# Which engine adds up the down projection's outputs, and in what order it does so

## The chip, the cores and the metric

The kernel runs on one core of a Trainium2 chip. The metric is the device time of one execution in microseconds (us), the median of several. An execution is also recorded by the hardware profiler; instruction times below are from that one, counted from the start of its span. Engines: TensorE (PE, matrix products), VectorE (DVE), ScalarE (ACT), GpSimd (POOL) and SyncE (SP, which issues most DMAs).

## The reference

One inference step of a decoder layer for 512 prompt tokens and 8 sample tokens (520 together), model width 2048, in float32: a mixer of a linear recurrence and gated DeltaNet heads, cross-attention to a memory, and SwiGLU, each between two RMS norms and added to the residual. The change touches only the end of SwiGLU:

```python
def swiglu(xn, p):
    return (jax.nn.silu(xn @ p['ffn_w_gate']) * (xn @ p['ffn_w_up'])) @ p['ffn_w_down']
...
    f = swiglu(rmsnorm(x, p['norm_ffn_pre']), p)
    x = x + rmsnorm(f, p['norm_ffn_post'])
```

The hidden width is 5632, so `ffn_w_down` is 5632 x 2048.

## The kernel before

**Precision.** Each float32 operand is split in two: a rounded high part (ScalarE copies to `w_hi`, `set_high`) and the rest (VectorE subtracts into `w_lo`, `set_low`). Three matmuls stand for one product: high x high, high x low, low x high.

**Fewer products.** Blocks of 2 x 2 are multiplied with seven products instead of eight (the Strassen-Winograd form). The tokens are two halves of 260. Each pair of hidden chunks (128 rows each) has a *set* of seven right-hand operands (`set_high`, `set_low`, pair number `kp`, 22 pairs, 8 slots in SBUF); each weight block has sums and differences that GpSimd makes (`down_sum`, three additions a slab). A product's result stands in one of seven PSUM banks, and VectorE's *combination* (`combine`, four additions, first lines 2989, 2992, 2995, 2998) joins the seven into four output blocks in `prods`. Its first addition needs ScalarE's copy of bank 0 (`first_product`, the *first copy*, line 1869).

**Order of the down projection.** The 44 hidden chunks are cut into four *parts* of 8, 12, 12 and 12 (`PARTS`). In each part the 16 output chunks are done in 8 *units* of two chunks (`UNITS`, 32 in all, `w`). A unit takes 2 weight *slabs* in the first part and 3 in the others: 88 slabs, counted here from 0 (in the code `n` is 176 more). A slab is 42 matmuls on TensorE: seven products, two pairs, three matmuls each. The bank order is that of the products; TensorE may write bank 1 for the next unit only after the combination's first addition of the last one (`pe.wait_ge(sem("combined"), 4 * n - 3)`), and it starts a slab only after the slab's split (`w_low`).

**The split of a slab** (`down_high` on ScalarE, `down_low` on VectorE) goes back and forth: ScalarE copies the raw blocks (line 1921) and then half of the sums into PSUM (1910, the *bank copy*), VectorE takes the rest of that half (3055, a *split piece*), ScalarE copies all sums (1926) and the other half (1910), VectorE takes the raw blocks' rest (3063) and the other half (3055). While TensorE works on slab n, the engines split slab n + 2. The bank copy of slab n waits for VectorE to be done with slab n - 1.

**Accumulating.** A unit's four blocks in `prods` are added to `ffn_out`. In the first part ScalarE copies them (`copy_out`, line 1952), in the two middle parts GpSimd adds them (`add_out` on `pool`, line 1054), in the last part VectorE does (`add_out` on `dve`, line 3085), after which ScalarE squares and weighs the chunks (`square_out`, 1965 and 1970) and GpSimd sums the squares (`add_square`, 1063). The next combination waits for `out_taken`.

**Set pairs.** The pairs 4 to 21 are loaded from HBM and split during the down projection at slabs written in `SET_AT` (`set_load` on ScalarE's queue; `set_high_down`, line 1941, copies; `set_low_down`, line 3071, subtracts). Pairs 4 to 7 are split at slabs 4, 6, 8, 10; 8 and 9 at slab 16; 10 at 27; 11 at 30; 12 and 13 at 39; 14 and 15 at 40; 16 at 51; 17 at 54; 18 and 19 at 63; 20 and 21 at 64. Slabs 27, 30, 39, 51, 54 and 63 are the last of their unit.

**Order on each engine** is the order of the loops, written by hand. For slab n, ScalarE: first pair's copy; in a unit's last slab the first copy; second pair's copy; split of slab n + 2; then in a unit's first slab `copy_out` or `square_out` of the unit before. VectorE: first pair's subtraction; if there are pairs, or in the last part, the unit's combination (in its last slab); second pair; split of slab n + 2; otherwise the combination here; in the last part the addition.

Of the kernel before, what the change touches and what calls it, by code (L numbers as in the profile page):

```python
# [61 lines left out]
def build(nc, i, o):  # L62
# [15 lines left out]
    FF = i["ffn_w_up"].shape[2] // P  # L78
# [16 lines left out]
    with ExitStack() as ctx:  # L95
# [35 lines left out]
        def sem(name):  # L131
            name = IN_SEQUENCE.get(name, (name, 0))[0]
            if name not in sems:
                sems[name] = ctx.enter_context(nc.semaphore(name))
            return sems[name]
# [24 lines left out]
        def at(name, shape, dt, offset):  # L160
            return nc.alloc_sbuf_tensor_at(name, shape, dt, offset=offset)
# [160 lines left out]
        prods = at("prods", [P, 7, HALF], F32, CONV + 4 * TB)  # L322
# [43 lines left out]
        ffn_out = at("ffn_out", [P, NC, T], F32, FFN_OUT)  # L366
# [158 lines left out]
        PARTS = [(0, 8), (8, 12), (20, 12), (32, 12)]  # L525
        assert sum(n for _, n in PARTS) == FF and all(n % KS == 0 for _, n in PARTS)
        UNITS = []
        n = UP
# [8 lines left out]
        def used_at(kp):  # L537

            p = next(p for p, (c0, cn) in enumerate(PARTS) if c0 <= 2 * kp < c0 + cn)
            return PART_SLAB[p] + (kp - PARTS[p][0] // 2) // 2  # L540

        def slot_free(kp):

            if kp < KP:
                return UP - 4 + kp // 2 + 1
            p = next(p for p, (c0, cn) in enumerate(PARTS) if c0 <= 2 * (kp - KP) < c0 + cn)
            return used_at(kp - KP) + (DB - 1) * (PARTS[p][1] // KS) + 1

        def set_load_at(kp):

            p = next(p for p, (c0, cn) in enumerate(PARTS) if c0 <= 2 * kp < c0 + cn)
            first = PARTS[p][0] // 2
            if p == 1 and kp < KP:
                return PART_SLAB[0] + 4 + 2 * (kp - first)
            if p > 1 and kp < first + 2:
                return PART_SLAB[p - 1] + 11 + 3 * (kp - first)
            return slot_free(kp) + 1

        SET_AT = {}
# [2 lines left out]
        assert all(n + 1 <= used_at(kp) for n, kps in SET_AT.items() for kp in kps)  # L562
        assert all(set_load_at(kp) > slot_free(kp) for kp in range(4, HP)) and sorted(SET_AT) == list(SET_AT)

        def down_tile(n):

            d = (n - UP) % 3
            return d if d < 2 else 3 if n == UP + 2 else 5

        def down_raw(n):  # L570

            return raw[(n - UP) % 3]

        def down_loaded(n):

            return sem(f"raw_loaded{(n - UP) % 3}"), 32 * (UP // 4 + (n - UP) // 3 + 1)

        def sums_of(n):

            return (w_sums if type(n) is not int or n < UP + 2 else down_sums)[n % 2]  # L580

        def ffn_chunk(c):

            return c ^ 1
# [184 lines left out]
        def _(pool):  # L769
# [34 lines left out]
            for k, l in enumerate(LEVELS):  # L804
                r = 1 << l
                odd = blocks_mask[:, k].rearrange("p (q o r) -> p q o r", o=2, r=r)[:, :, 1, :]
                n = P // (2 * r)
# [238 lines left out]
                pool.wait_ge(sem("down_summed"), done + 2)  # L1046
                pool.tensor_tensor(t[:, 3], raw_[:, :, 3], t[:, 2], ALU.subtract).then_inc(sem("down_summed"), 1)  # L1047

            def add_out(w):

                p, v, _, _ = UNITS[w]
                f = ffn_out[:, 2 * v:2 * v + 2].rearrange("p c (h t) -> p (c h) t", h=2)
                pool.wait_ge(sem("combined"), 4 * (FF + w) + 4)
                pool.tensor_tensor(f, f, prods[:, 0:4], ALU.add).then_inc(sem("out_taken"), 1)  # L1054

            def add_square(c):

                pool.wait_ge(sem("out_squared"), c + 1)
                if c == 0:
                    pool.tensor_copy(out_ssum[:], out_sq[:, 0]).then_inc(sem("out_added"), 1)  # L1060
                else:
                    pool.wait_ge(sem("out_added"), c)
                    pool.tensor_tensor(out_ssum[:], out_ssum[:], out_sq[:, c % 2], ALU.add).then_inc(sem("out_added"), 1)
# [6 lines left out]
            for w, (p, v, n0, ns) in enumerate(UNITS):  # L1070
                for n in range(n0, n0 + ns):
                    if n + 2 < END:
                        down_sum(n + 2)
                    if n == UP + 1:
                        hidden_sums(HP - 1)
                    if n == n0 and w:
                        if UNITS[w - 1][0] in (1, 2):
                            add_out(w - 1)
                        elif UNITS[w - 1][0] == 3:
                            for c in (2 * v - 2, 2 * v - 1):  # L1080
                                add_square(c)

# [139 lines left out]
        def _(act):  # L1222
# [351 lines left out]
            for n in range(TT - 1):  # L1574
# [10 lines left out]
                if n == TT - 2:  # L1585
                    act.wait_ge(*after("o_ms", 1))
                    v = [t[:].rearrange("p (h n) -> p h n", n=TT)[:, :, 0:TT - 1] for t in (o_root, o_ms)]
# [125 lines left out]
            for h in range(XH_):  # L1713
# [10 lines left out]
                for t in range(TT):  # L1724
                    n = h * DC + t
# [57 lines left out]
            for p in range(SLABS):  # L1783
# [11 lines left out]
                if p > ADD0 and (p - ADD0) % 2 and (p - ADD0) // 2 < KP:  # L1795
                    kp = (p - ADD0) // 2
# [115 lines left out]
            def down_high(n):  # L1912

                k = down_tile(n)
                act.wait_ge(*down_loaded(n))
                act.wait_ge(sem("w_used"), n - (3 if n < UP + 2 else 2))
                if n == UP + 5:
                    for h in range(2):
                        act.wait_ge(sem(f"h_stored{h}"), 16 * HP)
                    act.wait_ge(sem("h_sums_stored"), 32 * HP)  # L1920
                act.activation(w_hi[k][:, 0:6].rearrange("p (a b) c -> p a (b c)", a=2), down_raw(n)[:, :, 1:4].rearrange("p a b c -> p a (b c)"),
                               ACT.Copy).then_inc(sem("w_high"), 1)
                act.wait_ge(sem("down_summed"), 3 * (n - UP) + 1)
                high_sums(n, 0)
                act.wait_ge(sem("down_summed"), 3 * (n - UP) + 3)
                act.activation(w_hi[k][:, 6:14], sums_of(n)[:].rearrange("p s a c -> p (s a) c"), ACT.Copy).then_inc(sem("w_high"), 1)
                high_sums(n, 1)
# [58 lines left out]
            for w, (p, v, n0, ns) in enumerate(UNITS):  # L1986
                for n in range(n0, n0 + ns):
                    for kp in range(4, HP):
                        if set_load_at(kp) == n + 1:
                            set_load(kp)  # L1990
                    kps = SET_AT.get(n + 1, [])
                    for kp in kps[:1]:
                        set_high_down(kp)
                    if n == n0 + ns - 1:
                        first_product(FF + w)
                    for kp in kps[1:]:
                        set_high_down(kp)
                    if n + 2 < END:
                        down_high(n + 2)
                    if n == n0 and w and UNITS[w - 1][0] == 0:  # L2000
                        copy_out(w - 1)
                    if n == n0 and w and UNITS[w - 1][0] == len(PARTS) - 1:
                        square_out(w - 1)
# [13 lines left out]
        def _(dve):  # L2017
# [763 lines left out]
            for h in range(XH_):  # L2781
# [8 lines left out]
                for t in range(TT):  # L2790
                    n = h * DC + t
# [266 lines left out]
            def down_low(n):  # L3058

                k = down_tile(n)  # L3060
                dve.wait_ge(sem("w_high"), 2 * n + 1)
                low_sums(n, 0).then_inc(sem("sums_low"), 1)
                dve.tensor_tensor(w_lo[k][:, 0:6].rearrange("p (a b) c -> p a (b c)", a=2), down_raw(n)[:, :, 1:4].rearrange("p a b c -> p a (b c)"),
                                  w_hi[k][:, 0:6].bitcast(F32).rearrange("p (a b) c -> p a (b c)", a=2), ALU.subtract)
                dve.wait_ge(sem("w_high"), 2 * n + 2)
                low_sums(n, 1).then_inc(sem("w_low"), 1)

            def set_low_down(kp):

                dve.wait_ge(sem("h_high"), kp + 1)  # L3070
                dve.tensor_tensor(set_low[:, kp % KP], set_raw[:, kp % KP], set_high[:, kp % KP].bitcast(F32),  # L3071
                                  ALU.subtract).then_inc(sem("h_split"), 1)
# [50 lines left out]
            for w, (p, v, n0, ns) in enumerate(UNITS):  # L3123
                out = down_out if w < len(UNITS) - 1 else last_out
                for n in range(n0, n0 + ns):
                    kps = SET_AT.get(n + 1, [])
                    for kp in kps[:1]:
                        set_low_down(kp)
                    early = kps or p == len(PARTS) - 1
                    if early and n == n0 + ns - 1:  # L3130
                        out(w)
                    for kp in kps[1:]:
                        set_low_down(kp)
                    if n + 2 < END:
                        down_low(n + 2)
                    if not early and n == n0 + ns - 1:
                        out(w)
                    if n == n0 + ns - 1 and w < len(UNITS) - 1 and p == len(PARTS) - 1:
                        add_out(w)

            dve.wait_ge(sem("out_added"), NC - 2)
# [4 lines left out]
            for c in (NC - 2, NC - 1):  # L3146
                n = NORM["norm_ffn_post"] + ffn_chunk(c)
# [5 lines left out]
            for a in range(Y_TILES):  # L3153
                _, t, rows, y = y_tile(a)
# [772 lines left out]
```

## Time and profile before

| | us |
|---|---|
| median of three runs | 3064.79 (3063.46 to 3065.22) |
| profiled execution | 3061.94 |
| its span | 3060.3 |
| TensorE busy | 2961.7 (97%) |
| VectorE busy | 2106.1 (69%) |
| ScalarE busy | 1441.3 (47%) |
| GpSimd busy | 679.5 (22%) |

The profile lists instructions with start, duration, line and tiles, and what ended the idle time before them. A busy engine may still wait inside its span; where it does, the waits view names who it waited for. In the part concerned GpSimd is busier than these shares say: its digit is 6 to 8 tenths in the slices from 2600 us on.

### The profile page before, as it was taken

The page shows a single profiled execution, that of the slowest core. Times are in us where ns is not written, and L with a number is a line of the kernel's source. Part 1 is how long each engine was busy: PE and PEld are TensorE (multiplying, and loading weights), DVE is VectorE, ACT ScalarE, POOL GpSimd, SP SyncE. Part 2 cuts the span into 40 slices and gives each one's busy share as a digit, 9 for nine tenths or more (in the row PEclk, how much of TensorE's full clock was granted, in tenths as well). Part 3 has the DMA queues.
Part 4 walks back from the last instruction along what each step waited for, and adds up shares of the span by engine and source line. Part 5 has one row for each costly group of instructions (what it writes and reads, how often), then busy time and mean ns, then how long its engine had stood idle before and what let it go on. Part 6 is the DMA issues. An engine that isn't in the chain of part 4 may idle for free.

```text
span 3060.3 us, 60529 instructions
## 1 busy us (share of the span) xinstructions
PE 2961.7 (97%) x23609; PEld 2843.8 (93%) x23609; DVE 2106.1 (69%) x2964; ACT 1441.3 (47%) x2213; POOL 679.5 (22%) x588
## 2 busy tenths in 40 slices
PE   8999999999999999999997999999999999999999
PEld 6789999998889999987797999999999999999998
DVE  4544337454766487666367899999999997777776
ACT  5442444234365464443356443334433346756666
POOL 0000000001253000000000112222222216688874
PEclk9999999999999999999999999999999999999999
DMA  7553223322216557896765444444444445434434
GB/s 273 186 186 110 82 73 90 96 89 79 77 28 200 167 186 243 275 338 221 255 207 160 121 124 134 127 127 127 125 134 124 123 128 180 140 121 147 157 106 154
DMA packets 457729, 460.61 MB, mean 151 GB/s; under 512 B 22635, under 2 KB 421004, under 8 KB 449695
## 3 DMA queue, kind: packets, MB, share of 16 engines
q1 hardware_dynamic: 436922, 357.88, 37.4%
q0 software_dynamic: 11712, 69.55, 6.0%
q10 hardware_dynamic: 8944, 31.12, 2.8%
q8 instruction: 100, 1.64, 0.2%
q14 instruction: 51, 0.42, 0.0%
HBM read 416.00 MB, written 42.74 MB: 150 GB/s over the span
## 4 chain that ended last, share of the span: by engine, by line
PE 74%; DVE 10%; POOL 5%; issue 4%; ACT 4%; DMA 2%; ACTq 0%; DVEq 0%; SPq 0%; POOLq 0%
PE ps L3238 17%; PE ps L3647 16%; PE ps L3844 10%; PE ps L3846 9%; PE ps L3845 9%; PE ps L3235 5%; POOL down_sums L1042 2%; DVE w_lo L3055 1%; DVE w_low L2077 1%; POOL down_sums L1045 1%; POOL down_sums L1047 1%; ACT w_high L1244 1%; POOL ffn_out L1054 1%; DVE set_low L3071 1%; DMA w_raw<-in_xa_wo 1%
## 5 line engine op out<-in xcount | busy, mean ns | idle before, releaser
L3844 PE MATMUL ps<-set_high,w_hi 128*128 128x260 f32 x3584 | 1016.2, 284 | 30.8 <-DVE prods L2989 14.2
L3846 PE MATMUL ps<-set_high,w_lo 128*128 128x260 f32 x3584 | 1014.2, 283 | 0.0
L3845 PE MATMUL ps<-set_low,w_hi 128*128 128x260 f32 x3584 | 1013.9, 283 | 0.0
L2077 DVE TENSOR_TENSOR w_low<-w_raw,w_high 128x1024 fp32r<-128x1024 f32 x354 | 434.9, 1229 | 622.5 <-ACT w_high L1244 621.9
L3844 PEld LDWEIGHTS ps<-set_high,w_hi 128*128 128x128 f32 x3584 | 676.2, 189 | 36.2 <-DVE prods L2989 16.3
L1244 ACT ACTIVATE w_high<-w_raw 128x1024 fp32r<-128x1024 f32 x356 | 377.1, 1060 | 642.1 <-PE ps L3647 299.4
L3846 PEld LDWEIGHTS ps<-set_high,w_lo 128*128 128x128 f32 x3584 | 677.4, 189 | 0.0
L3845 PEld LDWEIGHTS ps<-set_low,w_hi 128*128 128x128 f32 x3584 | 675.9, 189 | 0.0
L1808 ACT ACTIVATE w_hi<-raw 128x768 fp32r<-128x768 f32 x168 | 142.3, 847 | 467.0 <-PE ps L3846 467.0
L3238 PE MATMUL ps<-x_high,w_high 128*128 128x260 f32 x1568 | 318.7, 285 | 2.7 <-DVE w_low L2077 2.5
L3238 PE MATMUL ps<-x_low,w_high 128*128 128x260 f32 x1568 | 314.4, 282 | 0.0
L3238 PE MATMUL ps<-x_high,w_low 128*128 128x260 f32 x1568 | 313.9, 281 | 0.0
L3647 PE MATMUL ps<-x_high,w_high 128*128 128x264 f32 (+1 forms) x1024 | 297.0, 290 | 7.8 <-DVE w_low L2077 7.6
L3647 PE MATMUL ps<-x_low,w_high 128*128 128x264 f32 (+1 forms) x1024 | 292.4, 286 | 0.0
L3647 PE MATMUL ps<-x_high,w_low 128*128 128x264 f32 (+1 forms) x1024 | 291.9, 285 | 0.0
L1023 POOL TENSOR_TENSOR h_sums<-h_out,h_out 128x260 f32<-128x260 f32 x22 | 91.5, 4158 | 851.0 <-DVE h_out L3023 851.0
L3238 PEld LDWEIGHTS ps<-x_high,w_high 128*128 128x128 f32 x1568 | 240.7, 188 | 9.0 <-issue 4.8
L3238 PEld LDWEIGHTS ps<-x_low,w_high 128*128 128x128 f32 x1568 | 241.5, 188 | 0.0
L3238 PEld LDWEIGHTS ps<-x_high,w_low 128*128 128x128 f32 x1568 | 241.0, 188 | 0.0
L2917 DVE TENSOR_TENSOR w_lo<-w_sums,w_hi 128x1024 fp32r<-128x1024 f32 x168 | 216.1, 1287 | 0.0
L2910 DVE TENSOR_TENSOR w_lo<-raw,w_hi 128x768 fp32r<-128x768 f32 x168 | 170.2, 1013 | 63.8 <-ACT w_hi L1808 62.1
L3647 PEld LDWEIGHTS ps<-x_high,w_high 128*128 128x128 f32 x1024 | 196.2, 192 | 19.0 <-issue 17.0
(562 smaller groups left out, 5390.6 us busy)
## 6 DMA issues: line engine op xcount, KB each, us to landing
w_raw<-in_w_in SPq DMA_DIRECT2D x96, 512.0 KB
raw<-in_ffn_w_up SPq DMA_DIRECT2D x176, 256.0 KB, 2.9
raw<-in_ffn_w_gate SPq DMA_DIRECT2D x176, 256.0 KB, 3.2
raw<-in_ffn_w_down SPq DMA_DIRECT2D x176, 256.0 KB, 3.1
w_raw<-in_w_out SPq DMA_DIRECT2D x64, 512.0 KB
w_raw<-in_xa_wq SPq DMA_DIRECT2D x64, 512.0 KB
w_raw<-in_xa_wo SPq DMA_DIRECT2D x64, 512.0 KB
set_raw<-h_mid ACTq DMA_DIRECT2D x22, 910.0 KB, 5.6
```

Of the source, the lines that this page charges most:

```text
L1023: pool.tensor_tensor(h_sums[:, 1], h_out[0][:, HALF:T], h_out[1][:, HALF:T], ALU.add).then_inc(sem("h_sums"), 1)
L1244: act.activation(w_high[:, slot], w_raw[:, (g.slab0 + jj) % RAW], ACT.Copy).then_inc(sem("w_high_ready"), 1)
L1808: act.activation(w_hi[k][:, 0:6].rearrange("p (a b) c -> p a (b c)", a=2), raw[k][:, :, 1:4].rearrange("p a b c -> p a (b c)"), ACT.Copy). ...
L2077: dve.tensor_tensor(w_low[:, slot], w_raw[:, (g.slab0 + jj) % RAW], w_high[:, slot].bitcast(F32), ALU.subtract).then_inc(sem("w_low_ready" ...
L2910: dve.tensor_tensor(lo[:, 0:6].rearrange("p (a b) c -> p a (b c)", a=2), raw[k][:, :, 1:4].rearrange("p a b c -> p a (b c)"), hi[:, 0:6].b ...
L2917: dve.tensor_tensor(lo[:, 6:14], sums[:].rearrange("p s a c -> p (s a) c"), hi[:, 6:14].bitcast(F32), ALU.subtract).then_inc(sem("w_low"), 1)
L3235: ins = pe.matmul(ps[:, b + 2 * m, 0:g.width], x[:, c, m * P:(m + 1) * P], g.slab_of(w, slot)[:, k], **flags)
L3238: ins = pe.matmul(ps[:, b + 2 * m + h, 0:HALF], wk, x[:, c, h * HALF:(h + 1) * HALF], **flags)
L3647: ins = pe.matmul(ps[:, b + m, 0:g.tokens.stop - g.tokens.start], w[:, slot, k, m * P:(m + 1) * P], x[:, c0 + k, g.tokens], start=c0 + k = ...
L3844: pe.matmul(ps[:, bank, 0:HALF], high, set_high[:, kp, x], start=s + half == 0, stop=False)
L3845: pe.matmul(ps[:, bank, 0:HALF], high, set_low[:, kp, x], start=False, stop=False)
L3846: ins = pe.matmul(ps[:, bank, 0:HALF], low, set_high[:, kp, x], start=False, stop=s == len(tiles) - 1 and half == 1)
```

## The change

GpSimd's `add_out` is gone; VectorE adds for all parts but the first (`p` instead of `p == len(PARTS) - 1`). The pairs of a slab are sorted in two: `spare(n)` are those whose load comes later than the slot's freeing requires by more than one slab, `urgent(n)` the others. By the tables above, spare are 4, 5, 6, 7, 10, 11, 16 and 17; urgent are 8, 9, 12 to 15 and 18 to 21. Urgent pairs keep their places. Spare ones are copied and subtracted after the split of slab n + 2. The combination comes before the split only where there are urgent pairs, no longer in the whole last part.

```diff
+        def spare(n):
+            return [kp for kp in SET_AT.get(n, []) if set_load_at(kp) > slot_free(kp) + 1]
+        def urgent(n):
+            return [kp for kp in SET_AT.get(n, []) if kp not in spare(n)]
...
-            def add_out(w):                      # GpSimd
-                p, v, _, _ = UNITS[w]
-                f = ffn_out[:, 2 * v:2 * v + 2].rearrange("p c (h t) -> p (c h) t", h=2)
-                pool.wait_ge(sem("combined"), 4 * (FF + w) + 4)
-                pool.tensor_tensor(f, f, prods[:, 0:4], ALU.add).then_inc(sem("out_taken"), 1)
...
                     if n == n0 and w:            # GpSimd
-                        if UNITS[w - 1][0] in (1, 2):
-                            add_out(w - 1)
-                        elif UNITS[w - 1][0] == 3:
+                        if UNITS[w - 1][0] == 3:
...
-                    kps = SET_AT.get(n + 1, [])  # ScalarE
+                    kps = urgent(n + 1)
                     for kp in kps[:1]:
                         set_high_down(kp)
...
                     if n + 2 < END:
                         down_high(n + 2)
+                    for kp in spare(n + 1):
+                        set_high_down(kp)
...
-                    kps = SET_AT.get(n + 1, [])  # VectorE
+                    kps = urgent(n + 1)
                     for kp in kps[:1]:
                         set_low_down(kp)
-                    early = kps or p == len(PARTS) - 1
+                    early = kps
                     if early and n == n0 + ns - 1:
                         out(w)
                     for kp in kps[1:]:
                         set_low_down(kp)
                     if n + 2 < END:
                         down_low(n + 2)
+                    for kp in spare(n + 1):
+                        set_low_down(kp)
                     if not early and n == n0 + ns - 1:
                         out(w)
-                    if n == n0 + ns - 1 and w < len(UNITS) - 1 and p == len(PARTS) - 1:
+                    if n == n0 + ns - 1 and w < len(UNITS) - 1 and p:
                         add_out(w)
```

## Rows read from the trace of the kernel before

**Rows 1.** The page's first line.

```profile
span 3060.3 us, 60529 instructions
```

**Rows 2.** TensorE's waits, 2554 to 3036.1: who for, us in all, times, longest.

```profile
PE ps L3844 <- DVE prods L2989: 14.2, 10, 2.6
PE ps L3844 <- DVE w_lo L3055: 12.8, 10, 3.1
```

**Rows 3.** Stretches: length, busy us (instructions) PE PEld DVE ACT POOL, PEclk, DMA.

```profile
2590.20:2636.40 46.20, 41.30 (x339) 40.48 (x337) 36.76 (x46) 32.77 (x44) 27.55 (x26) 1.00 0.43 142
2703.20:2738.90 35.70, 32.76 (x255) 31.96 (x254) 26.92 (x28) 21.22 (x29) 27.71 (x22) 0.95 0.33 109
2738.90:2774.10 35.20, 35.20 (x296) 35.20 (x295) 25.31 (x30) 22.08 (x31) 28.34 (x23) 1.00 0.50 177
2774.10:2789.50 15.40, 12.03 (x86) 11.62 (x84) 15.04 (x13) 9.30 (x11) 13.45 (x7) 0.89 0.34 125
2835.90:2870.70 34.80, 30.95 (x254) 30.34 (x254) 26.94 (x28) 21.20 (x29) 27.67 (x22) 1.00 0.34 111
2921.30:2928.00 6.70, 6.68 (x43) 6.68 (x44) 3.98 (x6) 4.66 (x7) 4.90 (x5) 0.75 0.50 159
2928.00:3036.10 108.10, 106.61 (x884) 105.83 (x883) 68.94 (x96) 75.91 (x114) 76.50 (x70) 1.00 0.36 123
```

**Rows 4.** ScalarE in order of time, slab 33: start, us, line, tiles [idle before].

```profile
2739.80 0.39 ACT L1869 ACTIVATE prods<-ps 128x260 f32<-128x260 f32 x1 [0.74 <-PE ps L3846]
...
2742.29 0.59 ACT L1910 ACTIVATE ps<-down_sums 128x512 fp32r<-128x512 f32 x1
```

**Rows 5.** VectorE in order of time, slabs 33 and 34.

```profile
2743.59 0.69 DVE L2989 TENSOR_TENSOR prods<-ps,prods 128x520 f32<-128x520 f32 x1
...
2745.72 0.70 DVE L2998 TENSOR_TENSOR prods<-ps,prods 128x520 f32<-128x520 f32 x1
...
2746.93 2.82 DVE L3063 TENSOR_TENSOR w_lo<-raw,w_hi 128x768 fp32r<-128x768 f32 x1
```

**Rows 6.** VectorE in order of time, slabs 75 to 78.

```profile
2973.17 0.69 DVE L2989 TENSOR_TENSOR prods<-ps,prods 128x520 f32<-128x520 f32 x1
...
2977.98 1.24 DVE L3085 TENSOR_TENSOR ffn_out<-ffn_out,prods 128x1040 f32<-128x1040 f32 x1
2979.13 0.68 DVE L3055 TENSOR_TENSOR w_lo<-down_sums,ps 128x512 fp32r<-128x512 f32 x1
2979.73 0.95 DVE L3063 TENSOR_TENSOR w_lo<-raw,w_hi 128x768 fp32r<-128x768 f32 x1
...
2989.02 0.69 DVE L2989 TENSOR_TENSOR prods<-ps,prods 128x520 f32<-128x520 f32 x1
```

**Rows 7.** ScalarE in order of time, slab 27.

```profile
2703.48 1.71 ACT L1941 ACTIVATE set_high<-set_raw 128x1820 fp32r<-128x1820 f32 x1
```

**Rows 8.** ScalarE in order of time, slab 9.

```profile
2609.37 1.06 ACT L1952 ACTIVATE ffn_out<-prods 128x1040 f32<-128x1040 f32 x1
```

**Rows 9.** VectorE in order of time, slab 27.

```profile
2705.23 2.25 DVE L3071 TENSOR_TENSOR set_low<-set_raw,set_high 128x1820 fp32r<-128x1820 f32 x1 [0.89 <-ACT set_high L1941]
```

**Rows 10.** GpSimd in order of time, slab 34.

```profile
2746.50 2.44 POOL L1054 TENSOR_TENSOR ffn_out<-ffn_out,prods 128x1040 f32<-128x1040 f32 x1 [2.00 <-DVE prods L2998]
```

**Rows 11.** VectorE in order of time, slabs 40 and 41.

```profile
2779.22 2.55 DVE L3063 TENSOR_TENSOR w_lo<-raw,w_hi 128x768 fp32r<-128x768 f32 x1
...
2782.29 5.09 DVE L3071 TENSOR_TENSOR set_low<-set_raw,set_high 128x1820 fp32r<-128x1820 f32 x2
```

**Rows 12.** GpSimd in order of time, slabs 41 and 78.

```profile
2782.51 2.96 POOL L1042 TENSOR_TENSOR down_sums<-raw 128x512 f32<-128x512 f32 x1 [1.56 <-DVE w_lo L3055]
...
2983.82 1.27 POOL L1042 TENSOR_TENSOR down_sums<-raw 128x512 f32<-128x512 f32 x1
```

**Rows 13.** ScalarE in order of time, slabs 77 and 78.

```profile
2980.39 1.15 ACT L1965 ACTIVATE out_sq<-ffn_out 128x520 f32<-128x520 f32 x2
...
2988.25 0.37 ACT L1869 ACTIVATE prods<-ps 128x260 f32<-128x260 f32 x1
```

## Prediction

> **What bounds the kernel now.** The change lies in the down projection, 88 weight slabs between 2554 and 3036 us of a 3060.3 us span [rows 1]. I read TensorE's waits there first: 14.2 us for the combination's first addition (which frees accumulator bank 1) and 12.8 us for the last piece of a weight split [rows 2]. Then the table of stretches, for where [rows 3]. Slabs 33 to 39 take 35.2 us with TensorE busy throughout: 5.03 us a slab, 0.12 a matmul, and bank 1 is wanted 6 matmuls, 0.72 us, into a unit. Against 5.03 per slab: slabs 6 to 13 of the first part (2590.2 to 2636.4) lose 6.0 us; two stretches of 6 slabs with the early-loaded set pairs 10, 11, 16 and 17 lose 10.1 together (35.7 + 34.8 - 60.4); the two slabs where the second part meets the third lose 5.3 (where the third meets the fourth the same again); slab 66 loses 1.7 without a wait, its clock granted at 0.75; the other 21 slabs of the last part lose 2.5 (108.1 - 105.6).
>
> So TensorE waits for a chain that goes ScalarE, VectorE, ScalarE for each slab, and for what is queued in it. From a unit without loss: ScalarE takes the unit's first copy at 2739.80 and the slab's second bank copy at 2742.29 [rows 4]; the last split piece follows on VectorE and the combination starts at 2743.59 [rows 5], so first copy to combination is 3.79. The combination lasts 2.83 (to 2745.72 + 0.70). A split piece lasts 0.68 (2979.13 in [rows 6]).
>
> **First part (pairs 4 to 7 moved behind the split).** They come on the first slab of a two-slab unit; today the pair's copy stands ahead of the next slab's split. Afterwards the ring that sets the pace is combination 2.83, split piece 0.68, bank copy 0.59, set copy 1.71 [rows 7], output copy 1.06 [rows 8], first copy to combination 3.79: 10.66, some 0.1 to 0.2 less because neighbours overlap at their ends, so 10.5 against 10.06 of matmuls. Four units lose 0.45 each instead of 1.5: -4.2. Bounds: -6.0 (all goes) and +2 (each set subtraction on VectorE is late by 0.5 more than today).
>
> **Pairs 10, 11, 16 and 17.** These fall on the last slab of their unit, and there the pair's VectorE subtraction, though behind the split, still stands ahead of the combination. Today copy and subtraction go first (2703.48 and 2705.23, [rows 7, 9]), then the combination; the split comes late. Afterwards: second bank copy 3.4 into the slab (2742.29 - 2738.9), set copy behind it until 5.65, then 2.25 of subtraction or a little less, the combination's first addition of 0.69 done 8.45 into the slab, where TensorE wants it at 5.03 + 0.72 = 5.75. That is 2.7 per pair, 10.8 for four, against 10.1 now: +0.7. The stall changes its name (from split to combination) and hardly its size.
> Its shape matters, though. The granted clock falls below 1 in three stretches, 0.95, 0.89 and 0.75 [rows 3], with stalls of up to 2.6 and 3.1 us around them [rows 2]; the first part's stalls of 1.5 leave 1.00. Where nothing else waited, the half-speed piece cost 1.67 (slab 66). Today those near the pairs lie under a split that is late anyway; afterwards the splits are early and nothing hides them. I take three of four: +5.0. Bounds for pairs and clock together: -1.3 (2.2 per stall, clock kept) and +10.4 (all four lose clock, and 0.75 to GpSimd).
>
> **Additions of the middle parts.** GpSimd loses an addition of 2.44 us per unit [rows 10]; VectorE gains one of 1.24 [rows 6]. While GpSimd's ran, the split's subtraction beside it took 2.82 [rows 5] where another takes 0.95 [rows 6], so VectorE has 0.6 less per unit. In most of these 16 units TensorE has no idle time to give back, as in 2738.9 to 2774.1, and the addition delays the next split by 1.2 in a slab with room for it: 0. Bounds -1 and +1.2.
> The Trainium skill ("GPSIMD Engine Reference", section "Engine selection") puts a two-input elementwise addition on VectorE, since GpSimd is about twice as slow; 2.44 against 1.24 agrees, and taken alone it speaks for a gain.
>
> **Where parts meet (slabs 40, 41 and 64, 65).** Here the addition is queued ahead of two set subtractions that the next split waits for. Gain: the split's subtraction that takes 2.55 beside GpSimd's addition [rows 11] falls to 0.95, so slab 41 starts 1.6 earlier. Loss: 1.24 of addition, and alternation with GpSimd. Today the two subtractions take 5.09 together instead of at most 4.5 [rows 9, 11], and GpSimd's sum 2.96 instead of 1.27 [rows 12]: each waits for the other's whole operation. With three VectorE operations in a row instead of two, all three GpSimd sums of the slab come between: split done about 16.0 after slab 40's start, 15.4 now, +0.6 at each place. The 4 us stall at the first should also lose clock, of which half falls on a following stall: +0.7. Sum +1.9, bounds -3.2 (no alternation) and +5.
> The Trainium skill ("SBUF — State Buffer", section "Who interferes with whom") states that a VectorE instruction with two SBUF inputs excludes a GpSimd one that reads SBUF; the 2.96 agrees. By it the move gains nothing here; by the shorter duration alone it would gain 1.2.
>
> **Last part: split two ahead, combination, addition.** Today the combination goes before the split. Ring afterwards, combination to combination: 2.83, and 0.1 for the addition's wait; 1.15 from the addition to the next split piece; 1.26 from there (2979.13) to the squares (2980.39, [rows 13]); 7.86 from the squares to the next first copy (2988.25), in which GpSimd's two square sums stand ahead of the next slab's weight sums; then 3.79, the split of one more slab, which today comes after the combination. Sum 17.0 per unit against 15.09 of matmuls and 15.85 today (2973.17 to 2989.02, [rows 6]). The lead of the first units is used up first, so I put the losses at 0.5, 1.6 and four times 1.95: 9.9 against 2.5 now, +7.4. Bounds 0 (the earlier first copy shortens the ring as much as the split lengthens it) and +13 (each GpSimd sum takes 1 us longer beside VectorE).
>
> SP's loads, GpSimd's sums and the set loads in ScalarE's queue keep their order; they wait for earlier splits, which get no later except in the last part, where they have most of a slab to spare.
>
> **Sum.** -4.2 + 0.7 + 5.0 + 0 + 1.9 + 7.4 = +10.8. The profiled execution took 3061.94, so 3072.7; the median of the runs is 2.85 above it, hence 3075.6.
>
> **Rivals.**
> *GpSimd's addition was the real holder (faster).* The late splits at the pairs and boundaries each contain a subtraction of 2.55 to 2.83 beside that addition. If that gain stays (1.6 at each boundary, no alternation), the first part gives 4.2 and the rest stands even, the sum is -7.4: 3057.4. For it: that inflated subtraction; against: the pair's subtraction ahead of the combination, and the last part's ring. It decides if that ring stays under 15.3. The selection rule cited above would have it so. Chance 0.1.
> *The last part costs little.* Its ring is no longer than now plus 0.25 a unit (+1.5), and the clock stays up at two of the four pairs: -4.2 + 0.7 + 3.3 + 1.9 + 1.5 = +3.2: 3068. For it: TensorE loses only 2.5 there now. Against: the squares' path of 7.86 has no slack. Chance 0.2.
> *Everything adds up.* All four pairs lose clock (+1.7) and GpSimd's sums stretch the last ring by 0.7 for five units (+3.5): +16, 3081. For it: a sum of 2.96 instead of 1.27 shows what meeting VectorE costs. Against: such meetings are seldom on the ring. Chance 0.15.
> That those four pairs do not get behind the combination, whatever "behind the split" suggests, is part of the forecast, whose chance is 0.55 (own range 3071 to 3079).
>
> **Chances.** Within 0.2% (6.1 us) this kernel's measurement cannot tell a change from none. Faster takes the first rival, 0.1; same the second, 0.2; slower the forecast and the third, 0.7. The range, 3061 to 3083, leaves out most of the faster rival.
>
> **What would show it.** Right: four TensorE stalls of about 2.7 us ending on the combination's first addition at slabs 28, 31, 52 and 55, with the splits there two slabs ahead; first-part stalls under 0.6; in the last part a stall of about 1.9 per unit ending on the same addition, and 17.0 between combinations. Wrong: pairs whose stall is gone, a last part at 15.1 per unit, or slab 42 starting 13.9 after slab 40 instead of 16.

## The result, and the profile after

The changed kernel took 3080.84 us (median of five, 3079.13 to 3084.06) against 3064.79 before. The ratio on record is 1.0061, 95% interval 1.005 to 1.0071 (the quotient of these two medians is 1.0052). It is slower, as forecast; the forecast of 3075.6 was 5.2 us too low. The profiled execution took 3081.66; its span, the page's first line, answers to [rows 1]:

```profile
span 3080.0 us, 60529 instructions
```

TensorE's waits over the down projection, 2560 to 3056.3 (who for, us in all, times, longest), answer to [rows 2]: 12 us more on the combination's first addition, and less on split pieces.

```profile
PE ps L3847 <- DVE prods L2990: 26.1, 13, 3.0
PE ps L3847 <- DVE w_lo L3056: 10.5, 5, 3.5
PE ps L3847 <- DVE set_low L3072: 0.8, 1, 0.8
```

The same stretches of the kernel as in [rows 3], same columns (length, busy us of PE, PEld, DVE, ACT, POOL, then PEclk and DMA):

```profile
2595.70:2637.10 41.40, 41.15 (x338) 40.41 (x337) 34.98 (x45) 32.56 (x43) 29.63 (x26) 1.00 0.45 147
2704.80:2742.80 38.00, 32.20 (x255) 31.78 (x254) 25.12 (x30) 20.74 (x28) 21.61 (x19) 0.96 0.35 110
2742.80:2778.00 35.20, 35.20 (x296) 35.20 (x295) 22.55 (x30) 21.57 (x30) 19.39 (x19) 1.00 0.49 168
2778.00:2793.60 15.60, 10.57 (x87) 10.16 (x85) 15.16 (x14) 9.36 (x12) 9.56 (x6) 0.98 0.34 130
2840.20:2878.30 38.10, 32.16 (x255) 31.74 (x254) 25.50 (x30) 20.75 (x28) 22.79 (x19) 0.96 0.35 111
2929.00:2935.70 6.70, 6.70 (x43) 6.70 (x44) 5.00 (x7) 5.14 (x8) 4.76 (x4) 0.75 0.49 159
2935.70:3056.30 120.60, 110.28 (x884) 109.03 (x884) 75.26 (x96) 75.47 (x113) 75.91 (x70) 0.97 0.33 110
```

Set against the terms of the forecast (lengths from first matmul to first matmul):

| slabs | before | after | forecast | measured |
|---|---|---|---|---|
| 6 to 13 (pairs 4 to 7) | 46.2 | 41.4 | -4.2 | -4.8 |
| 27 to 32 and 51 to 56 (pairs 10, 11, 16, 17) | 35.7 + 34.8 | 38.0 + 38.1 | +5.7 | +5.7 |
| 40 to 43 and 64 to 66 (parts meet) | 26.6 + 22.1 | 27.0 + 22.2 | +1.9 | +0.5 |
| 67 to 87 (last part) | 108.1 | 120.6 | +7.4 | +12.5 |
| the other slabs | | | 0 | +0.6 |
| sum | 481.9 | 496.4 | +10.8 | +14.5 |

The span grew by 19.7, since the stage also begins 5.7 later (2559.9, before 2554.2), in code that is the same. Over the twelve profiles of this study that start lies between 2554.2 and 2560.2 and follows no edit (2560.2 was a kernel faster than before). So 5.7 of the 19.7 is taken here as a difference between two executions and no work of the change. Stretches with the same code differ a little too: slabs 27 to 32 and 51 to 56 together took 70.5 in the kernel before, and 69.4 and 70.0 in experiments 2 and 7, which leave them as they were. A difference of 1 us in one row of one profile is therefore no finding.

**A pair's stall.** VectorE, slabs 27 and 28, and TensorE's two matmuls around the stall (start, us, line, tiles, idle before and who ended it). Both splits are done (the last piece at 2708.89, two slabs ahead); the pair's subtraction still stands ahead of the combination:

```profile
2708.89 0.68 DVE L3056 TENSOR_TENSOR w_lo<-down_sums,ps 128x512 fp32r<-128x512 f32 x1
2710.45 2.46 DVE L3072 TENSOR_TENSOR set_low<-set_raw,set_high 128x1820 fp32r<-128x1820 f32 x1 [0.89 <-ACT set_high L1940]
2712.83 0.68 DVE L2990 TENSOR_TENSOR prods<-ps,prods 128x520 f32<-128x520 f32 x1
```
```profile
2710.39 0.28 PE L3849 MATMUL ps<-set_high,w_lo 128*128 128x260 f32 x1
2713.57 0.39 PE L3847 MATMUL ps<-set_high,w_hi 128*128 128x260 f32 x1 [2.90 <-DVE prods L2990]
```

3.18 from matmul to matmul instead of 0.12: 3.06 lost. The four of them lost 3.06, 3.06, 3.13 and 3.13, and two (the first and the last) are followed by matmuls at half clock.

**The last part's ring**, one unit, on VectorE, ScalarE and GpSimd:

```profile
2969.79 0.69 DVE L2990 TENSOR_TENSOR prods<-ps,prods 128x520 f32<-128x520 f32 x1
...
2985.22 1.86 DVE L3064 TENSOR_TENSOR w_lo<-raw,w_hi 128x768 fp32r<-128x768 f32 x1
2987.01 0.67 DVE L3056 TENSOR_TENSOR w_lo<-down_sums,ps 128x512 fp32r<-128x512 f32 x1
2987.61 0.68 DVE L2990 TENSOR_TENSOR prods<-ps,prods 128x520 f32<-128x520 f32 x1
```
```profile
2975.06 1.15 ACT L1964 ACTIVATE out_sq<-ffn_out 128x520 f32<-128x520 f32 x2
...
2982.93 0.37 ACT L1868 ACTIVATE prods<-ps 128x260 f32<-128x260 f32 x1
...
2985.05 1.06 ACT L1925 ACTIVATE w_hi<-down_sums 128x1024 fp32r<-128x1024 f32 x1 [0.53 <-POOL down_sums L1055]
2986.01 0.58 ACT L1909 ACTIVATE ps<-down_sums 128x512 fp32r<-128x512 f32 x1
```
```profile
2975.76 2.76 POOL L1064 TENSOR_TENSOR out_ssum<-out_ssum,out_sq 128x520 f32<-128x520 f32 x2 [5.10 <-ACT out_sq L1964]
...
2981.37 2.00 POOL L1050 TENSOR_TENSOR down_sums<-raw 128x512 f32<-128x512 f32 x1
...
2984.27 0.74 POOL L1055 TENSOR_TENSOR down_sums<-raw,down_sums 128x256 f32<-128x256 f32 x1
2984.97 1.30 POOL L1050 TENSOR_TENSOR down_sums<-raw 128x512 f32<-128x512 f32 x1
```

Combination to combination 17.82 (2969.79 to 2987.61). To the squares 5.27 (forecast 5.34), from there to the next first copy 7.87 (7.86), from there to the combination 4.68 (3.79). GpSimd sits idle for 5.10 with the squares' sum at the head of its queue, and the weight sums that the next splits need stand behind it.

### The profile page after: what moved, and what is told of

Read it like the earlier page. It is cut to its first block, busy times and chain, and to the rows that moved or that the text cites. A ratio compares the mean times of both kernels' runs of the same rounds, so it can differ in the third digit from the quotient of the medians.

```text
span 3080.0 us, 60529 instructions
## 1 busy us (share of the span) xinstructions
PE 2972.0 (96%) x23609; PEld 2853.7 (93%) x23609; DVE 2100.0 (68%) x2980; ACT 1438.6 (47%) x2213; POOL 629.8 (20%) x572
## 4 chain that ended last, share of the span: by engine, by line
PE 80%; DVE 9%; ACT 4%; issue 3%; DMA 2%; POOL 1%; ACTq 0%; DVEq 0%; SPq 0%; POOLq 0%
PE ps L3241 17%; PE ps L3650 16%; PE ps L3847 12%; PE ps L3849 11%; PE ps L3848 11%; PE ps L3238 5%; DVE set_low L3072 1%; DVE w_low L2078 1%; DVE w_lo L3056 1%; ACT w_high L1243 1%; DMA w_raw<-in_xa_wo 1%; PE ps L3741 1%; PE ps L3717 1%; ACT set_high L1940 1%; DVE w_lo L3064 1%
```

## Experiments

Each ratio is the one on record, to the kernel before, run on the same chip beside it (medians of before 3063.25 to 3063.97; their quotients differ from it by up to 0.0006).

**1. The last part's order back** (changed kernel, the combination ahead of the split again):

```diff
-                    early = kps
+                    early = kps or p == len(PARTS) - 1
```

> The changed kernel with the last part's old order (combination, split, addition) and nothing else undone. Ring theory: the order of the last part makes the 12.5 us that its slabs 67 to 87 gained (108.1 to 120.6), so they take 108 to 109 again and the kernel 3068. Rival, mutual waiting of VectorE and GpSimd: those slabs stay slow whatever the order, 118 or more, and the kernel takes 3078 to 3081.

3068.10; ratio 1.0011 (1.0002 to 1.0021). The last part:

```profile
2935.60:3044.10 108.50, 106.65 (x884) 105.82 (x883) 70.25 (x96) 76.03 (x114) 75.97 (x70) 1.00 0.36 122
```

It is back at 108.5 [rows 3]: 12 us of the loss come from that order.

**2. That order alone** (kernel before, the reverse edit):

```diff
-                    early = kps or p == len(PARTS) - 1
+                    early = kps
```

> The kernel before with the last part's new order (split, combination, addition) alone. Ring theory: the order alone costs it, slabs 67 to 87 take 118 to 121 and the kernel 3075 to 3077. Rival, the order is harmful only together with the additions and pairs moved ahead of it: 3064 to 3067.

3078.37; ratio 1.0050 (1.0033 to 1.0067). The last part, and VectorE's combinations in it:

```profile
2927.10:3050.80 123.70, 112.01 (x884) 110.54 (x883) 75.57 (x97) 75.27 (x113) 76.81 (x71) 0.96 0.32 108
```
```profile
2962.73 0.69 DVE L2989 TENSOR_TENSOR prods<-ps,prods 128x520 f32<-128x520 f32 x1
...
2980.57 0.68 DVE L2989 TENSOR_TENSOR prods<-ps,prods 128x520 f32<-128x520 f32 x1
```

17.84 again. The order makes the long ring by itself, whoever adds in the middle parts; it costs a little more here than expected (123.7 for 118 to 121).

**3. The square sums a slab later** (changed kernel), to see whether the ring passes through GpSimd's queue:

```diff
-                    if n == n0 and w:
+                    if n == n0 + 1 and w:
                         if UNITS[w - 1][0] == 3:
```

> The changed kernel with GpSimd's two square sums put one slab later (behind the weight sums of the next slab), VectorE's order as in the change. Ring theory: the ring of the last part passes through these two sums (2.75 us), so it falls from 17 to 14.3 a unit, under the 15.1 of the matmuls; slabs 67 to 87 take 106 to 109 and the kernel 3067 to 3069. Rival, the combination is late only because it stands behind the split on VectorE: 118 or more, 3078 to 3081.

3064.81; ratio 1.0003 (0.9994 to 1.0013). The last part, and GpSimd's square sums in it:

```profile
2933.90:3040.20 106.30, 106.25 (x884) 105.83 (x883) 71.55 (x96) 73.39 (x113) 80.24 (x70) 1.00 0.37 125
```
```profile
2970.05 2.76 POOL L1064 TENSOR_TENSOR out_ssum<-out_ssum,out_sq 128x520 f32<-128x520 f32 x2 [1.27 <-ACT out_sq L1964]
```

GpSimd idles 1.27 before them instead of 5.10, having made the next weight sums meanwhile, and with VectorE's order unchanged the last part loses 0.7 instead of 15.0. So the ring was: combination, addition, the next split piece, squares, square sums, weight sums, the rest of the split, combination. Cutting it at one place takes the loss away, and the kernel came out below the expected 3067 to 3069.

**4. Pairs behind the addition** (changed kernel; VectorE's spare pairs after the combination):

```diff
-                    for kp in spare(n + 1):
-                        set_low_down(kp)
                     if not early and n == n0 + ns - 1:
                         out(w)
                     if n == n0 + ns - 1 and w < len(UNITS) - 1 and p:
                         add_out(w)
+                    for kp in spare(n + 1):
+                        set_low_down(kp)
```

> The changed kernel with VectorE's subtraction of a spare pair put behind the unit's combination and addition. Theory that the subtraction ahead of the combination is the stall: the four stalls of 3.1 at slabs 28, 31, 52 and 55 and the half clock at two of them (15.9 us in slabs 27 to 32 and 51 to 56) vanish, 60.5 for these 12 slabs, kernel 3065. Rival, ScalarE and VectorE simply have too much work in these slabs: the stall comes back at the next split, at least half of it stays, 3073 or more.

3064.90; ratio 1.0002 (0.9991 to 1.0013). The two stretches with pairs 10, 11, 16 and 17:

```profile
2702.40:2733.50 31.10, 30.50 (x255) 30.29 (x254) 24.38 (x29) 20.15 (x27) 18.18 (x17) 1.00 0.38 120
...
2831.10:2862.00 30.90, 30.34 (x254) 30.13 (x253) 24.28 (x29) 20.08 (x27) 17.97 (x16) 1.00 0.39 122
```

30.2 is the matmuls' own time (six slabs of 5.03). The 15.7 us that the changed kernel loses there are gone but for 1.6, clock included.

**5. The four pairs alone** (kernel before, pairs 10, 11, 16 and 17 behind the split, GpSimd still adding; VectorE's lines are shown, ScalarE's copies move in the same way):

```diff
+        def spare(n):
+            return [kp for kp in SET_AT.get(n, []) if kp in (10, 11, 16, 17)]
+        def urgent(n):
+            return [kp for kp in SET_AT.get(n, []) if kp not in (10, 11, 16, 17)]
...
-                    kps = SET_AT.get(n + 1, [])
+                    kps = urgent(n + 1)
...
+                    for kp in spare(n + 1):
+                        set_low_down(kp)
```

> The kernel before with pairs 10, 11, 16 and 17 alone moved behind the split, still ahead of the combination; additions stay on GpSimd. Theory that the place ahead of the combination makes a stall of 3 us by itself, whoever adds: slabs 27 to 32 and 51 to 56 take 38 to 39.5 each instead of 35.7 and 34.8, kernel 3068 to 3072. Rival, as the prediction put it, the stall only changes its name: 35 to 36.5 each, 3062 to 3066.

3069.13; ratio 1.0018 (1.0008 to 1.0028).

```profile
2703.50:2742.20 38.70, 33.69 (x254) 33.27 (x253) 28.83 (x29) 21.12 (x29) 25.99 (x23) 0.91 0.33 106
...
2839.40:2876.60 37.20, 32.16 (x255) 31.74 (x254) 27.29 (x28) 20.91 (x29) 24.57 (x21) 0.95 0.35 111
```

75.9 together (76 to 79 expected) against 70.5 before and 76.1 after: the place ahead of the combination makes these stalls without help from the moved addition.

**6. The middle additions alone** (kernel before, VectorE adds instead of GpSimd, all orders as before):

```diff
-                        if UNITS[w - 1][0] in (1, 2):
-                            add_out(w - 1)
-                        elif UNITS[w - 1][0] == 3:
+                        if UNITS[w - 1][0] == 3:
...
-                    if n == n0 + ns - 1 and w < len(UNITS) - 1 and p == len(PARTS) - 1:
+                    if n == n0 + ns - 1 and w < len(UNITS) - 1 and p:
```

> The kernel before with the middle parts' additions on VectorE and nothing else. Theory that GpSimd's addition held the split at the late pairs: the subtraction of 2.8 beside it falls to 0.95, slabs 27 to 32 and 51 to 56 take 2 to 3 us less each, slabs 33 to 39 stay at 35.2, where parts meet nothing is gained; kernel 3058 to 3060. Rival, the 1.24 us on VectorE cost as much as they free: 3063 to 3066.

3057.24; ratio 0.9980 (0.9970 to 0.9989): faster, where the prediction put 0. The two stretches, and the end of VectorE's split behind the combination of 2712.63:

```profile
2709.70:2740.70 31.00, 30.49 (x255) 30.28 (x254) 24.81 (x29) 19.93 (x27) 21.54 (x16) 1.00 0.38 121
...
2838.70:2869.00 30.30, 30.30 (x254) 30.14 (x253) 24.74 (x29) 19.82 (x27) 21.45 (x16) 1.00 0.39 123
```
```profile
2716.13 0.95 DVE L3061 TENSOR_TENSOR w_lo<-raw,w_hi 128x768 fp32r<-128x768 f32 x1
2717.00 0.68 DVE L3053 TENSOR_TENSOR w_lo<-down_sums,ps 128x512 fp32r<-128x512 f32 x1
```

The last piece starts 4.37 after the combination. In the kernel before it started 6.09 after it (2707.39 to 2713.48), because the subtraction there stood beside GpSimd's addition of 2710.30 to 2712.74:

```profile
2710.73 2.83 DVE L3063 TENSOR_TENSOR w_lo<-raw,w_hi 128x768 fp32r<-128x768 f32 x1
```

GpSimd's own queue was not the holder: after its addition it idled 1.56 for VectorE. With 0.95 in place of 2.83 the split is in time, and the stretch's first stall goes. Its second stall, 2.2 at slab 31, has one link more, which the prediction did not have. In the kernel before, ScalarE's copy of pair 11 waits there for the pair's load:

```profile
2722.47 1.72 ACT L1941 ACTIVATE set_high<-set_raw 128x1820 fp32r<-128x1820 f32 x1 [2.95 <-DMA set_raw<-h_mid]
```

The load stands behind the late split in ScalarE's queue. It was issued 3.5 us before slab 30 starts (2715.82, 2719.34); with the addition moved it is issued 5.2 before (2719.60, 2724.81), and the stall falls to 0.5. Together the stretches fall from 70.5 to 61.3, by 4.7 and 4.5 where 2 to 3 each were expected, and the kernel came out slightly below the expected 3058 to 3060. Some 2.5 of it is given back elsewhere: the whole stage is 475.2 long against 481.9.

**7. The first part's pairs alone** (kernel before, pairs 4 to 7 behind the split; the edit of experiment 5 with these conditions):

```diff
+            return [kp for kp in SET_AT.get(n, []) if kp < KP]
...
+            return [kp for kp in SET_AT.get(n, []) if kp >= KP]
```

> The kernel before with pairs 4 to 7 alone moved behind the split. Ring theory: slabs 6 to 13 take 41.5 to 42 instead of 46.2, the rest as before, kernel 3059 to 3060. Rival, the gain hangs on the other edits or is taken back in the slabs that follow: 3062 or more.

3059.25; ratio 0.9981 (0.9971 to 0.9991).

```profile
2591.50:2633.40 41.90, 41.37 (x339) 40.55 (x338) 35.57 (x45) 32.57 (x43) 29.98 (x26) 1.00 0.45 146
```

-4.3 against the 46.2 of [rows 3], forecast -4.2.

**8. The good parts together** (changed kernel with the edits of experiments 1 and 4):

```diff
-                    early = kps
+                    early = kps or p == len(PARTS) - 1
...
-                    for kp in spare(n + 1):
-                        set_low_down(kp)
...
+                    for kp in spare(n + 1):
+                        set_low_down(kp)
```

> Both of these edits. If the two costs are separate: 3080.8 - 12.5 - 15.9 = 3052, about 12 under the kernel before, of which 4.8 comes from the first part's pairs and the rest from the pairs 10, 11, 16 and 17. Rival, work that is put off comes back later: 3060 or more.

3052.86; ratio 0.9964 (0.9949 to 0.9978), as expected (3052). By the profiles the last part (108.7) and the stretches of the four pairs (61.3) take 26.8 us less than in the changed kernel, nearly all of the 28.0 between the medians.

**9. The square sums later as well** (experiment 8 with the edit of experiment 3):

```diff
-                    if n == n0 and w:
+                    if n == n0 + 1 and w:
```

> The kernel of both edits with GpSimd's square sums a slab later and the additions where they were. It parts the last kernel's gain: by the ring theory slabs 67 to 87 fall from 108.7 to 106 and nothing else moves, so slabs 40 to 43 stay at 27.2, 64 to 66 at 22.2, kernel 3049 to 3050. Rival, the 2.3 us that slabs 64 to 66 gained came from the square sums too and the late addition is worth nothing: 3046 to 3047, with 64 to 66 at 20.

3050.65; ratio 0.9957 (0.9941 to 0.9974), an interval that overlaps that of experiment 8; the gain in the last part is read from the trace. Slabs 64 to 66 (22.2 expected) and the last part:

```profile
2894.70:2917.80 23.10, 18.03 (x129) 17.62 (x128) 19.17 (x20) 13.99 (x18) 15.06 (x11) 0.85 0.39 139
2917.80:3023.40 105.60, 105.60 (x884) 105.60 (x883) 75.80 (x96) 76.01 (x114) 80.66 (x69) 1.00 0.38 126
```

**10. And the addition behind the next split where parts meet** (experiment 9, with the addition of the units that end with slabs 39 and 63 put off):

```diff
+        def late(w):
+            return UNITS[w][0] > 0 and bool(urgent(UNITS[w][2] + UNITS[w][3]))
...
-                    if n == n0 + ns - 1 and w < len(UNITS) - 1 and p:
+                    if n == n0 and w and late(w - 1):
+                        add_out(w - 1)
+                    if n == n0 + ns - 1 and w < len(UNITS) - 1 and p and not late(w):
                         add_out(w)
```

> Pairs behind combination and addition, last part in its old order, GpSimd's square sums a slab later, and where parts meet the addition put behind the next slab's split. If the ring theory holds for the old order too (15.85 less 2.75), the last part's 21 slabs take 106; the late addition takes 1.2 or more off slabs 40 to 43 and 64 to 66; against the kernel of both edits 4 to 6 less, 3047 to 3049. Rival, the addition only moves to the next wait and the last part's stall stays: 3052 to 3054.

3046.27; ratio 0.9941 (0.9924 to 0.9957), the lowest median of all and faster than both kernels; the interval overlaps that of experiment 9. Slabs 40 to 43, 64 to 66 and the last part:

```profile
2764.90:2792.40 27.50, 22.48 (x171) 21.86 (x170) 25.20 (x27) 17.68 (x23) 19.95 (x15) 0.94 0.37 129
...
2893.10:2912.90 19.80, 15.63 (x128) 15.22 (x127) 18.44 (x20) 13.76 (x18) 12.94 (x9) 1.00 0.37 133
2912.90:3018.60 105.70, 105.70 (x884) 105.70 (x883) 76.47 (x98) 76.39 (x115) 83.29 (x71) 1.00 0.39 130
```

The last part runs without a stall in both. The put-off addition took 3.3 off slabs 64 to 66, but most of that is clock: slab 66 by itself took 7.5 in experiment 9 and 5.1 here, and the stall ahead of it shrank only by 0.9. Off slabs 40 to 43 it took nothing (27.5, and 27.3 in experiment 9), where at least 1.2 was expected. TensorE's waits there say why:

```profile
2779.57 0.39 PE L3853 MATMUL ps<-set_high,w_hi 128*128 128x260 f32 x1 [2.64 <-DVE w_lo L3060]
...
2787.95 0.39 PE L3853 MATMUL ps<-set_high,w_hi 128*128 128x260 f32 x1 [0.85 <-DVE prods L2994]
```

In experiment 9 the first wait, ahead of slab 42, was 3.50, and the second was not there. VectorE now has the addition between two splits, and two of its subtractions beside GpSimd's sums take 1.45 and 2.06 instead of 0.95. The combination comes 7.65 after slab 42 starts instead of 6.00, and the 0.9 won at the first wait is lost at the second. At this place the expectation's rival, that the addition only moves to the next wait, came true.

## Why the prediction was right in direction and short in size

**First part: right** (-4.8 measured, -4.3 alone, -4.2 forecast; combinations 10.3 to 10.5 apart in the stretch, 10.5 forecast).

**Last part: the step that failed, by size.** "Sum 17.0 per unit" came out at 17.8. Of its terms, only "then 3.79" was wrong. That first copy to combination was read from a middle unit without loss, where GpSimd's 128x512 sum ended at 2742.22, just as the split's subtraction began (2742.12), so that the subtraction took 0.95 and GpSimd's next sum was the one that waited (1.37 instead of 0.74). Here it is 4.68. ScalarE's copy of the sums waits 0.53 for GpSimd's third sum, and the raw blocks' subtraction takes 1.86 beside GpSimd's next sum instead of 0.95. The subtraction ends last and would cost the 0.9 by itself; at 0.95 it would leave the last piece to the bank copy, which the wait puts off to 2986.59, only 0.42 before the measured 2987.01. So both had to be foreseen. The Trainium skill ("SBUF — State Buffer", section "Who interferes with whom") says that a VectorE operation with two SBUF inputs and a GpSimd one that reads SBUF shut each other out; the 1.86 agrees. The rest of the miss is the lead: I let the first units use it up (0.5, 1.6, four times 1.95), while the first lost 1.4 and the five others 13.6, 2.7 on average. Together 15.0 where I had 9.9. The third rival had this term nearly right ("GpSimd's sums stretch the last ring by 0.7"), and its 3081 lies closest, partly by luck, since its other half, all four pairs losing clock, did not come true.

**Pairs 10, 11, 16 and 17: right sum, wrong account.** The stalls came where they were forecast, ending on the combination's first addition, at 3.1 each instead of 2.7, partly since the first subtraction took 2.46 and not 2.25; two of four lost clock instead of three. That the sum is +5.7 as forecast is luck: the stalls cost 1.6 more and the clock 1.7 less. And "the stall changes its name (from split to combination) and hardly its size" hid two opposite effects:

| kernel | slabs 27 to 32 + 51 to 56 |
|---|---|
| before | 70.5 |
| addition moved alone | 61.3 |
| pairs moved alone | 75.9 |
| both (the changed kernel) | 76.1 |

**The middle additions: "0" failed as a term of its own.** I looked for TensorE time to give back in slabs 33 to 39, where there is none, and had the 2.82 in hand without asking what it cost at the late pairs. It cost some 9 us there, by the split and the pair's load that stands behind it (experiment 6); the 6 us that the kernel gained lie far outside the bounds of -1 and +1.2. The first rival ("GpSimd's addition was the real holder") was true of the kernel before; the pair's new place threw its gain away, and 5.7 more. The Trainium skill ("GPSIMD Engine Reference", section "Engine selection") prefers VectorE for such an addition; alone it gains, as 0.998 shows.

**Where parts meet: right in shape.** The three VectorE operations alternate with GpSimd's sums as forecast. VectorE and GpSimd, slab 41:

```profile
2784.60 1.23 DVE L3086 TENSOR_TENSOR ffn_out<-ffn_out,prods 128x1040 f32<-128x1040 f32 x1
2785.76 5.66 DVE L3072 TENSOR_TENSOR set_low<-set_raw,set_high 128x1820 fp32r<-128x1820 f32 x2
```
```profile
2787.07 2.44 POOL L1053 TENSOR_TENSOR down_sums<-raw,down_sums 128x256 f32<-128x256 f32 x1
2789.58 2.42 POOL L1055 TENSOR_TENSOR down_sums<-raw,down_sums 128x256 f32<-128x256 f32 x1
```

Two subtractions take 5.66 (5.09 in [rows 11]), and slab 42 starts 15.5 after slab 40 (16.0 forecast, 15.4 before). The 0.7 for the clock at the first place did not come either: slabs 40 to 43 show a mean clock of 0.94 in both kernels, so as much was lost there before. That makes +0.5 instead of +1.9.

**The sum.** Last part +5.1, places where parts meet -1.4, the rest nothing in sum (first part -0.6, the other slabs +0.6): the stage's 14.5 against 10.8. The other 1.5 of the 5.2 between forecast and median is within what executions differ by.

Left open: why the stage starts later in some executions, and why two of the four equal stalls lose the clock and two do not (all four did in experiments 1 and 3).

## What to carry to other kernels

Follow each in-order queue all the way round before moving work in it: an order that brings one engine's work forward can put another engine's queue (here GpSimd's square sums) on a ring that paces everything, and the remedy may be to move that other entry. Price two edits at one place together and apart, since a stall takes the latest of several causes: a gain from one is lost when the other leaves a later holder. A duration borrowed from one stretch can be too short on a ring where the engines' operations meet in another order.

## What the runs showed of the hardware

**Half clock can cost nothing.** The last part of the changed kernel, unit by unit from first matmul to first matmul (columns as above):

```profile
2967.20:2986.50 19.30, 16.86 (x128) 16.65 (x127) 12.69 (x16) 12.77 (x19) 13.51 (x14) 0.91 0.32 106
2986.50:3002.80 16.30, 15.38 (x128) 15.17 (x127) 9.67 (x14) 9.95 (x16) 10.67 (x11) 1.00 0.23 69
3002.80:3020.70 17.90, 15.43 (x129) 15.22 (x128) 11.30 (x15) 11.35 (x18) 12.19 (x13) 1.00 0.27 88
```

The first has a stretch at 1.2 GHz after a stall of 2.4 us and loses 1.5 more to slow matmuls, the next stalls that much less (0.9 on the same wait); combinations stay 17.8 apart. The third stalls 2.5 us and keeps 2.4 GHz. While another ring sets the pace, the clock is no term of the sum; where TensorE is the bound it is (6.70 for slab 66's 5.03).

**Short operations pay for long ones.** VectorE's 128x768 subtraction took 0.95 with GpSimd quiet (at 2974.41), 1.86 beside a 128x512 sum on GpSimd and 2.8 beside the 128x1040 addition there; GpSimd's 128x256 sum took 0.74 alone and 2.4 between VectorE's set subtractions. The engine that comes second waits out the other's operation: the subtractions of 1.86 and 2.82 both end 0.81 after the GpSimd operation that had begun before them (2984.97 and 2746.50).
